# FFN gate and up tiles as seven half products per pair, down projection into eight banks, low parts of these weights on GpSimd

## The chip, the cores and the metric

The kernel runs on one core of one Trainium2 chip. The metric is the device time of one execution in microseconds (us); the median of three runs is compared. TensorE multiplies, VectorE, ScalarE and GpSimd work on SBUF tensors of 128 partitions (VectorE and ScalarE also on PSUM, which TensorE writes), and SyncE issues the DMAs. Engines wait for each other by semaphores.

## The reference

Several blocks with 1024 tokens and 1024 features run one after the other: a mixed layer (gated linear attention and latent attention), cross attention, a gated FFN, an even layer (SSD and convolution) and an odd one (differential attention). The change touches the FFN alone and the order of the projection in front of it. In the FFN, `h` is 1024 x 1024, gate and up weights are 1024 x 2816, the down weight is 2816 x 1024, all in float32:

```python
h = h + xo.reshape(b, s, XA_HEADS * XA_HEAD_DIM) @ xa_w_o[l]

fn = rms_norm(h, norm_ffn[l])
g = fn @ ffn_w_gate[l]
g_pad = jnp.pad(g, ((0, 0), (CONV_W - 1, 0), (0, 0)))
cw = ffn_conv_w[l]
g_conv = ffn_conv_b[l] + sum(cw[i] * g_pad[:, i:i + s] for i in range(CONV_W))
h = h + (jax.nn.silu(g_conv) * (fn @ ffn_w_up[l])) @ ffn_w_down[l]
```

## The kernel before

Activations lie transposed: features on partitions, tokens along the free dimension, so `k.h` is `[128, 8, 1024]`. All weights come as a stream of tiles of 128 x 1024 (eight 128 x 128 blocks for one group of 128 outputs). SyncE loads tile n into `w_raw[n % 2]` (L169). GpSimd splits it: `w_hi` is the tile rounded to the matmul's format (the cast, L187), `w_lo` is the rest (the subtraction, L189). Activations are split in the same way into `x_hi` (ScalarE) and `x_lo` (VectorE). One product of a block is then three matmuls (L194 to L196): hi x hi, lo x hi, hi x lo, each for 512 tokens. `linear_tile` does a whole tile: 2 halves of tokens x 8 blocks x 3 = 48 matmuls into one of the two PSUM accumulators `acc[n % 2]`.

`block_ffn` begins with the eight tiles of `xa_o` (four blocks each, 24 matmuls); VectorE adds each to `k.h` (L1872), ScalarE and VectorE split the row times its gain (L1754, L1758) and sum its squares (L233, L241). The norm's root is multiplied in behind the matmuls. Then come three parts of 8, 7 and 7 pairs, each pair a gate tile and an up tile. Per pair VectorE multiplies the gate tile by the root (L1893), runs the three convolution steps (L1895 to L1897), ScalarE applies silu (L1859), VectorE multiplies with the up tile (L1900) and the root (L1902), and the product is split (L1862, L1904). Behind the pairs of a part, eight down tiles with 7 or 8 blocks each are added to `k.h`. At the end the squares for the next norm are summed and `k.h` is stored.

GpSimd splits tile n when tile n - 2 is multiplied; SyncE loads tile n when tile n - 2 is split. All queues are in program order.

## Time and profile before

| | us |
|---|---|
| median of 3 runs (lowest, highest) | 3129.27 (3122.78, 3131.1) |
| profiled execution, span | 3128.7 |
| TensorE busy, matmuls | 3009.2 (16083) |
| VectorE busy | 1890.9 |
| ScalarE busy | 956.7 |
| GpSimd busy | 809.2 |

The FFN block runs from 753 to 1535 us of the span. Spans and medians differ by 0.6 us, so the profiled execution stands for the timed ones. A line's mean mixes its cases; minimum, median and maximum tell them apart, and a timeline tells which instruction lay beside which.

### The profile page before, as it was taken

To read this page: it belongs to the slowest core of one execution; us is meant where nothing else is said; L and a number is where in the kernel's file an instruction comes from. 1 tells how busy PE (TensorE), PEld (TensorE's weight loads), DVE (VectorE), ACT (ScalarE), POOL (GpSimd) and SP (SyncE) were. 2 spreads that over 40 slices of the span, in tenths; PEclk is the share of its full clock that TensorE was granted. 3 is DMA by queue.
4 is the path that set the end of the run, shared out by engine and by line. 5 is a ranking of instruction groups with operands and counts; after the bars stand their busy time and mean duration, and the time that the engine had idled before them with its cause. 6 is when DMAs were issued, how large, how long until landed. Compare 5 with 4: busy or idle time off the path is not lost. (4 is left out here: it accounts for less than half of the span.)

```text
span 3128.7 us, 40065 instructions
## 1 busy us (share of the span) xinstructions
PE 3009.2 (96%) x16083; PEld 2442.2 (78%) x16083; DVE 1890.9 (60%) x2779; ACT 956.7 (31%) x1846; POOL 809.2 (26%) x466
## 2 busy tenths in 40 slices
PE   8999999899999999999999999998999999999888
PEld 6778888777788888888777878786777787777767
DVE  5334676625653254254579898989634367777774
ACT  3232455224210000011333334344212344444431
POOL 3221000432433333333223323232232212211111
PEclk9999999999999999999999999999999999999999
DMA  3012000111111111112211212123332100010021
GB/s 136 28 34 98 14 1 15 43 52 37 58 48 53 47 47 54 51 50 67 87 41 48 74 48 81 41 81 119 108 104 68 41 28 28 28 34 28 9 80 68
DMA packets 49281, 170.37 MB, mean 54 GB/s; under 512 B 5200, under 2 KB 5472, under 8 KB 48224
## 3 DMA queue, kind: packets, MB, share of 16 engines
q1 hardware_dynamic: 49120, 168.15, 15.9%
q8 instruction: 110, 1.80, 0.2%
q14 instruction: 51, 0.42, 0.0%
HBM read 145.06 MB, written 23.07 MB: 54 GB/s over the span
## 5 line engine op out<-in xcount | busy, mean ns | idle before, releaser
L194 PE MATMUL acc<-x_hi,w_hi 128*128 128x512 f32 x2048 | 825.7, 403 | 27.5 <-DVE x_lo L810 10.5
L187 POOL CAST w_hi<-w_raw 128x1024 fp32r<-128x1024 f32 x217 | 241.6, 1113 | 2263.4 <-PE acc L196 1356.3
L196 PE MATMUL acc<-x_hi,w_lo 128*128 128x512 f32 x2048 | 802.1, 392 | 0.0
L195 PE MATMUL acc<-x_lo,w_hi 128*128 128x512 f32 x2048 | 801.7, 391 | 0.0
L189 POOL TENSOR_TENSOR w_lo<-w_raw,w_hi 128x1024 fp32r<-128x1024 f32 x217 | 547.3, 2522 | 17.4
L194 PEld LDWEIGHTS acc<-x_hi,w_hi 128*128 128x128 f32 x2048 | 387.3, 189 | 118.4 <-issue 16.6
L196 PEld LDWEIGHTS acc<-x_hi,w_lo 128*128 128x128 f32 x2048 | 386.8, 189 | 82.8
L195 PEld LDWEIGHTS acc<-x_lo,w_hi 128*128 128x128 f32 x2048 | 387.8, 189 | 77.8 <-issue 2.4
L2574 DVE SCALAR_TENSOR_TENSOR acc<-ev_upad,cols,acc 128x1024 f32<-128x1024 f32 x232 | 298.6, 1287 | 5.7
L194 PE MATMUL aux<-x_hi,w_hi 128*128 128x512 f32 x464 | 196.2, 423 | 0.7 <-POOL w_lo L189 0.7
L196 PE MATMUL aux<-x_hi,w_lo 128*128 128x512 f32 x464 | 182.3, 393 | 0.0
L195 PE MATMUL aux<-x_lo,w_hi 128*128 128x512 f32 x464 | 181.3, 391 | 0.0
L1872 DVE TENSOR_TENSOR h<-h,acc 128x1024 f32<-128x1024 f32 x32 | 39.0, 1219 | 187.8 <-PE acc L196 187.8
L1859 ACT ACTIVATE ffn_conv<-ffn_conv 128x1024 f32<-128x1024 f32 x22 | 23.3, 1061 | 413.6 <-DVE ffn_conv L1897 413.6
L194 PE MATMUL acc<-g_hi,w_hi 128*128 128x512 f32 x352 | 136.9, 389 | 0.0
L195 PE MATMUL acc<-g_lo,w_hi 128*128 128x512 f32 x352 | 136.9, 389 | 0.0
L196 PE MATMUL acc<-g_hi,w_lo 128*128 128x512 f32 x352 | 136.9, 389 | 0.0
L3294 DVE TENSOR_REDUCE diff_st<-acc 128x1 f32<-128x256 f32 (+7 forms) x128 | 96.1, 751 | 59.2 <-PE acc L3405 59.1
L3171 ACT ACTIVATE diff_e<-acc,diff_st 128x256 f32<-128x256 f32 (+7 forms) x128 | 94.4, 741 | 116.7 <-DVE diff_st L3295 114.7
L196 PEld LDWEIGHTS aux<-x_hi,w_lo 128*128 128x128 f32 x464 | 87.1, 188 | 19.6
L194 PEld LDWEIGHTS aux<-x_hi,w_hi 128*128 128x128 f32 x464 | 87.6, 189 | 14.3 <-POOL w_lo L189 1.5
L195 PEld LDWEIGHTS aux<-x_lo,w_hi 128*128 128x128 f32 x464 | 87.9, 189 | 12.5
(514 smaller groups left out, 5016.6 us busy)
## 6 DMA issues: line engine op xcount, KB each, us to landing
w_raw<-in_stream SPq DMA_DIRECT2D x217, 512.0 KB, 3.5
h<-in_x SPq DMA_DIRECT2D x16, 512.0 KB, 8.8
spill_h<-h SPq DMA_DIRECT2D x8, 512.0 KB, 5.4
spill<-ev_zst SPq DMA_DIRECT2D x8, 512.0 KB, 3.9
h_even<-spill_h SPq DMA_DIRECT2D x8, 512.0 KB, 11.6
ev_bz<-spill SPq DMA_DIRECT2D x8, 512.0 KB, 3.5
spill_h<-h_even SPq DMA_DIRECT2D x8, 512.0 KB, 5.3
h<-spill_h SPq DMA_DIRECT2D x8, 512.0 KB, 4.4
```

What stands on the lines that cost most here:

```text
L187: pool.tensor_copy(k.w_hi[slot][:], k.w_raw[slot][:]).then_inc(k.w_split, 1)
L189: pool.tensor_tensor(k.w_lo[slot][:], k.w_raw[slot][:], k.w_hi[slot][:].bitcast(F32), ALU.subtract).then_inc(k.w_split, 1)
L194: pe.matmul(out, w_hi, x_hi, start=start, stop=False)
L195: pe.matmul(out, w_hi, x_lo, start=False, stop=False)
L196: return pe.matmul(out, w_lo, x_hi, start=False, stop=stop)
L1859: act.activation(conv[:], conv[:], ACT.Silu).then_inc(s["silued"], 1)
L1872: dve.tensor_tensor(h, h, acc[:, n % 2, :], ALU.add).then_inc(summed, 1)
L2574: ins = dve.scalar_tensor_tensor(uc[:, j, :] if c == CONF_K - 1 else U, src, w, U, ALU.mult, ALU.add)
L3171: act.activation(e[:, t % 2, m, 0:n], acc[:, m, 0:n], ACT.Exp, scale=scale, bias=stat(t, m), accum_out=stat(t, 2 + m)).then_inc(s["exped"], 1)
L3294: step(dve.tensor_reduce(stat(t, 4 + m), acc[:, m, 0:n], AX, ALU.max))
```

## The change

Each pair of a gate tile G and an up tile U is computed by Strassen's scheme in Winograd's form. The eight feature blocks are cut in two halves of four (rows q and q + 4 of `k.h`), the tokens in two halves of 512. The weight has the four quarters G and U times first and second feature half. Seven products ("units", i = 0 to 6), each 4 blocks x 3 = 12 matmuls of 512 tokens, replace the eight of a pair. GpSimd forms four sums of weight quarters (`gu_s1` to `gu_s4`) per pair; the operands on the activation side (X11, X21, X22 and the sums T1 to T4, each split in hi and lo) are made once, at the start. A unit's weight takes one of eight slots (four in `w_hi`, `w_lo`, four in `gu_ring`), free when the unit eight before is multiplied. For the first eight units GpSimd makes high and low part, later ScalarE makes the high part and GpSimd every low part.

Three products share one bank in turn: ScalarE copies a bank's intermediate sum to SBUF (`keep`) before the next product adds to it, and VectorE adds the copies to other banks (`evict`), giving both halves of the gate tile and of the up tile. All pairs are done first, alternately in the four banks of `aux` and of `acc`; the products go to DRAM (`spill_g`), as does `k.h` (`spill_f`), whose place the odd pairs' raw weights, the copies and the convolution use. Then the down projection runs in 22 tiles of 48 matmuls: four outputs at a time in all eight banks, over eleven groups of two product tiles, read back twice from DRAM.

GpSimd's queue in the FFN, before, in the pairs (`w_hi0` and `w_hi1` are the two slots):

```order
L1811 UNCONDITIONAL_BRANCH
L187 CAST w_hi1<-w_raw1 128x1024
L189 TENSOR_TENSOR w_lo1<-w_raw1,w_hi1 128x1024
L187 CAST w_hi0<-w_raw0 128x1024
L189 TENSOR_TENSOR w_lo0<-w_raw0,w_hi0 128x1024
```

And now, pair 2 whole:

```order
L2034 TENSOR_TENSOR gu_s1_7234<-w_raw1 128x512
L2034 TENSOR_TENSOR gu_s2_7235<-gu_s1_7234,w_raw0 128x512
L2050 TENSOR_TENSOR gu_ring_7232<-w_raw0,gu_ring_7232 128x512
L2050 TENSOR_TENSOR gu_ring_7232<-gu_s1_7234,gu_ring_7232 128x512
L2050 TENSOR_TENSOR w_lo0<-gu_s2_7235,w_hi0 128x512
L2050 TENSOR_TENSOR w_lo1<-w_raw0,w_hi1 128x512
L2034 TENSOR_TENSOR gu_s3_7236<-w_raw0,w_raw1 128x512
L2050 TENSOR_TENSOR w_lo1<-gu_s3_7236,w_hi1 128x512
L2034 TENSOR_TENSOR gu_s4_7237<-w_raw0,gu_s2_7235 128x512
L2050 TENSOR_TENSOR w_lo0<-gu_s4_7237,w_hi0 128x512
L2050 TENSOR_TENSOR gu_ring_7232<-w_raw1,gu_ring_7232 128x512
```

A pair had two casts and two subtractions of 1024 columns; it has eleven two-input operations of 512, two of them right behind the sum from which ScalarE must first make the high part.

VectorE behind the last tile of xa_o, before:

```order
L1758 SCALAR_TENSOR_TENSOR x3_lo_7219<-h,cols,x3_hi_7218 128x1024
L241 TENSOR_TENSOR ffn_sum_7224<-ffn_sum_7224,ffn_sq0_7222 128x1024
L1758 SCALAR_TENSOR_TENSOR x3_lo_7219<-h,cols,x3_hi_7218 128x1024
L241 TENSOR_TENSOR ffn_sum_7224<-ffn_sum_7224,ffn_sq1_7223 128x1024
L1883 MEMSET ffn_gate_7225 128x2
```

And now (T1 to T3 are the operand sums; `h<-h` rows form them in place):

```order
L2309 TENSOR_TENSOR h<-h,acc 128x1024
L2303 TENSOR_TENSOR u_X11_lo_7221<-h,u_X11_hi_7220 128x512
L2282 TENSOR_TENSOR h<-h 128x512
L2317 TENSOR_TENSOR fn_sum_7239<-fn_sum_7239,fn_sq_7238 128x1024
L2303 TENSOR_TENSOR u_T1_lo_7223<-h,u_T1_hi_7222 128x512
L2294 SCALAR_TENSOR_TENSOR h<-h,cols 128x512
L2286 SCALAR_TENSOR_TENSOR h<-h,cols 128x512
L2300 SCALAR_TENSOR_TENSOR u_X21_lo_7227<-h,cols,u_X21_hi_7226 128x512
L2303 TENSOR_TENSOR u_T2_lo_7225<-h,u_T2_hi_7224 128x512
L2294 SCALAR_TENSOR_TENSOR h<-h,cols 128x512
L2288 SCALAR_TENSOR_TENSOR h<-h,cols 128x512 x2
L2303 TENSOR_TENSOR u_T3_lo_7229<-h,u_T3_hi_7228 128x512
```

The one split and one sum of squares that were left became a chain of some twenty operations of 512 columns, and the third product's and fifth product's operands stand at its end.

ScalarE at the same place and up to the first pairs, before:

```order
L1754 ACTIVATE x3_hi_7218<-h,cols 128x1024
L233 ACTIVATE ffn_sq1_7223<-h 128x1024
L1769 ACTIVATE ffn_root_7227<-aux,eps 128x1024
L1771 ACTIVATE ffn_root_7227<-ffn_root_7227 128x1024
L1857 UNCONDITIONAL_BRANCH
L1857 ISA
L1859 ACT_TABLE_LOAD
L1859 ACTIVATE ffn_conv_7226<-ffn_conv_7226 128x1024
```

And now (`gu_first` is the copy of product 0, `h<-aux` and the later `h<-acc` are the other copies):

```order
L2179 ACTIVATE u_T3_hi_7228<-h 128x512 x2
L2207 ACTIVATE gu_first_7233<-aux 128x512
L2179 ACTIVATE u_T3_hi_7228<-h 128x512 x2
L2177 ACTIVATE u_X22_hi_7218<-h,cols 128x512 x4
L2207 ACTIVATE h<-aux 128x512 x2
L2179 ACTIVATE u_T4_hi_7230<-h 128x512 x4
L2193 ACTIVATE w_hi0<-gu_s1_7234 128x512
L2193 ACTIVATE w_hi1<-gu_s2_7235 128x512
L2229 ACTIVATE ffn_root_7240<-acc,eps 128x1024
L2231 ACTIVATE ffn_root_7240<-ffn_root_7240 128x1024
L2193 ACTIVATE w_hi1<-h 128x512
L2193 ACTIVATE w_hi0<-gu_s3_7236 128x512
```

The copy of product 0 stands behind two high parts of T3; the first copy of pair 1 stands behind the rows above, with high parts of units 8 to 14.

The core of the diff; lines that only go are in the functions above:

```diff
+def added_product3(pe, out, w_hi, w_lo, x_hi, x_lo, stop):
+    pe.matmul(out, w_hi, x_hi, start=False, stop=False, skip_group_check=True)
+    pe.matmul(out, w_hi, x_lo, start=False, stop=False, skip_group_check=True)
+    return pe.matmul(out, w_lo, x_hi, start=False, stop=stop, skip_group_check=True)
...
+N_UNITS = 7 * FT
+UNIT_SLOT = [(0, 2, 3, 1, 4, 5, 6, 7)[u % 8] for u in range(N_UNITS)]
+UNIT_AFTER = [u - 8 for u in range(N_UNITS)]
+for _u in (N_UNITS - 2, N_UNITS - 1):
+    UNIT_SLOT[_u], UNIT_AFTER[_u] = UNIT_SLOT[_u - 4], _u - 4
+POOL_LOWS = N_UNITS
+POOL_HIGHS = 8
...
+    PRODUCTS = (("X11", 0), ("T1", 1), ("T2", 0), ("X21", 2), ("T3", 0), ("X22", 1), ("T4", 0))
...
+    def source(u):
+        p, i = divmod(u, 7)
+        return {0: raw(p, 0), 1: sums[0][:], 2: sums[1][:], 3: raw(p, 1), 4: sums[2][:], 5: sums[3][:], 6: raw(p, 3)}[i]
...
+    def wait_slot_free(eng, u):
+        if u >= 8:
+            eng.wait_ge(s["product"], UNIT_AFTER[u] + 1)
+        elif UNIT_SLOT[u] < 2:
+            eng.wait_ge(k.lin_done, wb - 1)
+        else:
+            eng.wait_ge(k.lin_done, wb)
+        if u == 7:
+            eng.wait_ge(s["evicted"], EVICTED["C11", 0])
...
+            def reload_products(m):
+                mm = m % FD
+                if m == 0:
+                    wait_product(sp, FT - 1, 2)
+                if m >= 2:
+                    sp.wait_ge(s["g_lo"], 2 * (m - 1))
+                else:
+                    sp.wait_ge(s["g_out0"], 16 * 2)
+                    sp.wait_ge(s["g_out1"], 16 * 2)
+                sp.dma_start(stage[m % 2][:], k.spill_g[:, 2 * mm:2 * mm + 2, :]).then_inc(s[f"g_back{m % 2}"], 16)
...
+                x, y, op = {1: (raw(p, 2), raw(p, 3), ALU.add), 2: (sums[0][:], raw(p, 0), ALU.subtract),
+                            3: (raw(p, 0), raw(p, 2), ALU.subtract), 4: (raw(p, 1), sums[1][:], ALU.subtract)}[i]
+                pool.tensor_tensor(sums[i - 1][:], x, y, op).then_inc(s["summed_w"], 1)
...
+            high(0)
+            low(0)
+            add(0, 1)
+            add(0, 2)
+            for u in (3, 1, 2):
+                high(u)
+                low(u)
+            add(0, 3)
+            high(4)
+            low(4)
+            add(0, 4)
+            for u in (5, 6, 7):
+                high(u)
+                low(u)
+            add(1, 1)
+            add(1, 2)
+            for u in (8, 9, 10):
+                low(u)
+            add(1, 3)
+            low(11)
+            add(1, 4)
+            low(12)
+            low(13)
+            for p in range(2, FT):
+                add(p, 1)
+                add(p, 2)
+                for u in range(4):
+                    low(7 * p + u)
+                add(p, 3)
+                low(7 * p + 4)
+                add(p, 4)
+                low(7 * p + 5)
+                low(7 * p + 6)
+            wait_product(pool, FT - 1, 0)
+            stream_splits(k, pool, da, end + 1)
...
+            def multiply(p, i):
+                u, (name, b) = 7 * p + i, PRODUCTS[i]
+                x_hi, x_lo = units[name]
+                w_hi, w_lo = slot_views(u)
+                wait_low(pe, u)
+                if i == 0 and p == 1:
+                    pe.wait_ge(s["root"], 1)
+                    pe.wait_ge(k.acc_free[1], wb // 2)
+                if i == 0 and p >= 2:
+                    pe.wait_ge(s["done"], p - 1)
+                if i in (2, 5, 4):
+                    pe.wait_ge(s["kept"], KEPT[{2: 0, 5: 1, 4: 2}[i], p])
+                if i == 6:
+                    pe.wait_ge(s["evicted"], EVICTED["C22", p])
+                opens = i in (0, 1, 3)
+                for q in range(4):
+                    if p == 0:
+                        wait_x_vec(pe, "lo", name, q)
+                    w = slice(q * P, (q + 1) * P)
+                    if opens:
+                        mm = product3(pe, bank(p, b), w_hi[:, w], w_lo[:, w], x_hi[:, q, :], x_lo[:, q, :], q == 0, q == 3)
+                    else:
+                        mm = added_product3(pe, bank(p, b), w_hi[:, w], w_lo[:, w], x_hi[:, q, :], x_lo[:, q, :], q == 3)
+                mm.then_inc(s["product"], 1)
...
+            for p in range(FT):
+                for i in range(7):
+                    multiply(p, i)
+                    if p == 0 and i == 3:
+                        pe.wait_ge(s["sq_sum"], KD - 1)
+                        pe.wait_ge(k.acc_free[0], wb // 2)
+                        for c in (0, HALF):
+                            mm = pe.matmul(acc[:, 0, c:c + HALF], k.ones, total_sq[:, c:c + HALF], start=True, stop=True)
+                        mm.then_inc(s["total"], 1)
+            for m in range(2 * FD):
+                n = da + m
+                slot, mm_ = n % 2, m % FD
+                for o in range(4):
+                    if m == 0 and o == 0:
+                        pe.wait_ge(s["done"], FT - 1)
+                    if m == 0 and o == 2:
+                        pe.wait_ge(s["evicted"], EVICTED["C11", FT - 1])
+                    if m == 0 and o == 3:
+                        pe.wait_ge(s["done"], FT)
+                    if m == FD:
+                        pe.wait_ge(s["out_added"], o + 1)
+                    for c in range(2):
+                        cols = slice(c * HALF, (c + 1) * HALF)
+                        for kk in range(2):
+                            if o == 0 and c == 0:
+                                pe.wait_ge(s["g_lo"], 2 * m + kk + 1)
+                            w = slice((2 * o + kk) * P, (2 * o + kk + 1) * P)
+                            last = product3(pe, outs[o][:, cols], k.w_hi[slot][:, w], k.w_lo[slot][:, w],
+                                            g_hi[m % 3][:, kk, cols], g_lo[m % 3][:, kk, cols],
+                                            mm_ == 0 and kk == 0, mm_ == FD - 1 and kk == 1)
+                    if o == 3:
+                        last.then_inc(k.lin_done, 1)
+                    elif mm_ == FD - 1:
+                        last.then_inc(s["out_done"], 1)
...
+            def keep(p, i):
+                wait_product(act, p, i)
+                if p:
+                    act.wait_ge(s["evicted"], EVICTED[("C11", "C22", "C12")[i], p - 1])
+                elif i:
+                    wait_x_vec(act, "lo", "T3", 2)
+                if p == 0 and i == 0:
+                    dst = first_copy[:]
+                    act.wait_ge(k.lin_done, wb)
+                else:
+                    dst = kept[i]
+                act.activation(dst, bank(p, (0, 1, 0)[i]), ACT.Copy).then_inc(s["kept"], 1)
...
+            x_ops(("hi", "T2", 3), ("hi", "T3", 0), ("hi", "T3", 1))
+            keep(0, 0)
+            x_ops(("hi", "T3", 2), ("hi", "T3", 3), *(("hi", "X22", q) for q in range(4)))
+            keep(0, 2)
+            keep(0, 1)
+            x_ops(*(("hi", "T4", q) for q in range(4)))
+            high(8)
+            high(9)
+            act.wait_ge(s["total"], 1)
+            act.activation(root[:], acc[:, 0, :], ACT.Ln, scale=1.0 / D, bias=k.eps[:, 0:1]).then_inc(s["root"], 1)
+            act.wait_ge(s["root"], 1)
+            act.activation(root[:], root[:], ACT.Exp, scale=-0.5).then_inc(s["root"], 1)
+            for u in range(10, 15):
+                high(u)
...
+            for p in range(1, FT):
+                for i in range(7):
+                    if i < 3:
+                        keep(p, i)
+                    if i == 2:
+                        silu(p - 1)
+                    for u in order.get(7 * p + i, ()):
+                        high(u)
+                    if p == FT - 1 and i == 4:
+                        g_high(0)
+                    if p == FT - 1 and i == 6:
+                        g_high(1)
...
+            def rooted(p):
+                dve.wait_ge(s["evicted"], EVICTED["C12", p])
+                dve.wait_ge(s["root"], 2)
+                step(dve.tensor_tensor(gate[:, 2:SEQ + 2], gate[:, 2:SEQ + 2], root[:], ALU.mult), wait=False)
...
+            def product(p):
+                dve.wait_ge(s["silued"], p + 1)
+                wait_product(dve, p, 6)
+                first, second = convs[p % 2][:, 0:HALF], convs[p % 2][:, HALF:SEQ]
+                step(dve.tensor_tensor(first, first, bank(p, 0), ALU.mult), wait=False)
+                step(dve.tensor_tensor(second, second, up, ALU.mult), wait=False)
+            def product_root(p):
+                step.wait()
+                dve.tensor_tensor(convs[p % 2][:], convs[p % 2][:], root[:], ALU.mult).then_inc(s["done"], 1)
...
+            for p in range(1, FT):
+                for i in range(7):
+                    if i == 0:
+                        rooted(p - 1)
+                    elif i == 1:
+                        conv_first(p - 1)
+                    elif i == 2:
+                        conv_last(p - 1)
+                    elif i == 3:
+                        evict("C11", p)
+                    elif i == 4:
+                        evict("C22", p)
+                        product_root(p - 1)
+                    elif i == 5:
+                        evict("C12", p)
+                    if i == 3:
+                        product(p - 1)
+                        step.wait()
+                    if p == FT - 1 and i == 5:
+                        g_low(0)
+            rooted(FT - 1)
+            conv_first(FT - 1)
+            conv_last(FT - 1)
+            product(FT - 1)
+            product_root(FT - 1)
+            g_low(1)
```

## Rows read from the trace of the kernel before

**Rows 1.** The page of the profile: its first line, and part 1, busy time by engine.

```profile
span 3128.7 us, 40065 instructions
...
PE 3009.2 (96%) x16083; PEld 2442.2 (78%) x16083; DVE 1890.9 (60%) x2779; ACT 956.7 (31%) x1846; POOL 809.2 (26%) x466
```

**Rows 2.** View of stretches: PE, PEld, DVE, ACT, POOL busy (count), clock, DMA, GB/s.

```profile
1200.00:1425.00 225.00, 225.00 (x994) 186.38 (x993) 92.50 (x57) 13.79 (x13) 75.05 (x44) 1.00 0.15 49
```

**Rows 3.** Waits of TensorE in the FFN block, 753 to 1535 us: total, times, longest.

```profile
PE aux L342 <- PEq L3429: 2.5, 1, 2.5
PE acc L194 <- DVE x_lo L1758: 1.6, 1, 1.6
```

**Rows 4.** Groups of instructions by line, same stretch: busy us, mean ns, idle before.

```profile
L189 POOL TENSOR_TENSOR w_lo<-w_raw,w_hi 128x1024 fp32r<-128x1024 f32 x77 | 185.1, 2404 | 6.1
```

**Rows 5.** Timeline, GpSimd and then VectorE, 1389 to 1396 us: start us, duration us.

```profile
1390.40 2.39 POOL L189 TENSOR_TENSOR w_lo<-w_raw,w_hi 128x1024 fp32r<-128x1024 f32 x1
...
1390.68 2.66 DVE L1895 TENSOR_SCALAR ffn_conv<-ffn_gate,cols 128x1024 f32<-128x1024 f32 x1 [0.27 <-DVE ffn_gate L1893]
```

**Rows 6.** Line L2111, GpSimd: minimum, median, maximum ns of one.

```profile
L2111 POOL TENSOR_TENSOR ev_xde<-ev_xtok,ev_tab x28: 607/618/1122, 1644.8 to 2143.5; 128x256 f32<-128x256 f32 x28
```

**Rows 7.** Timeline of GpSimd, instructions queued one behind the other, 667 to 672 us.

```profile
666.96 2.38 POOL L189 TENSOR_TENSOR w_lo<-w_raw,w_hi 128x1024 fp32r<-128x1024 f32 x1
669.29 1.04 POOL L187 CAST w_hi<-w_raw 128x1024 fp32r<-128x1024 f32 x1
670.40 2.41 POOL L189 TENSOR_TENSOR w_lo<-w_raw,w_hi 128x1024 fp32r<-128x1024 f32 x1
```

**Rows 8.** Groups by line, whole span, VectorE and then ScalarE.

```profile
L366 DVE TENSOR_TENSOR x_lo<-ev_scratch,x_hi 128x512 fp32r<-128x512 f32 x16 | 11.0, 686 | 0.1
...
L2372 ACT ACTIVATE ev_zst<-acc 128x512 f32<-128x512 f32 x32 | 19.0, 597 | 100.9 <-PE acc L196 100.9
...
L360 ACT ACTIVATE x_hi<-ev_scratch 128x512 fp32r<-128x512 f32 x16 | 10.1, 632 | 11.2 <-DVE ev_scratch L373 11.1
...
L1754 ACT ACTIVATE x_hi<-h,cols 128x1024 fp32r<-128x1024 f32 x8 | 9.2, 1154 | 27.0 <-DVE h L1872 26.9
```

**Rows 9.** Tile ffn_conv: minimum, median, maximum ns of its instructions.

```profile
L1895 DVE TENSOR_SCALAR ffn_conv<-ffn_gate,cols x22: 812/2660/2664, 816.6 to 1434.2; 128x1024 f32<-128x1024 f32 x22
...
L1900 DVE TENSOR_TENSOR ffn_conv<-ffn_conv,acc x22: 1220/1222/1223, 823.5 to 1443.8; 128x1024 f32<-128x1024 f32 x22
L1902 DVE TENSOR_TENSOR ffn_conv<-ffn_conv,ffn_root x22: 1224/3344/3357, 824.8 to 1445.0; 128x1024 f32<-128x1024 f32 x22
```

**Rows 10.** Timeline, GpSimd and then VectorE, 932 to 938 us.

```profile
933.74 3.31 POOL L189 TENSOR_TENSOR w_lo<-w_raw,w_hi 128x1024 fp32r<-128x1024 f32 x1
...
933.56 1.22 DVE L1902 TENSOR_TENSOR ffn_conv<-ffn_conv,ffn_root 128x1024 f32<-128x1024 f32 x1
```

**Rows 11.** DMA issues by line: count, KB each, median us from issue to landing.

```profile
spill_h<-h SPq DMA_DIRECT2D x8, 512.0 KB, 5.4
...
out<-h SPq DMA_DIRECT2D x8, 512.0 KB, 2.6
...
mem<-in_mem SPq DMA_DIRECT2D x1, 1024.0 KB, 5.3
```

**Rows 12.** View of stretches, around an idle of TensorE from 2283.6 to 2288.9 us.

```profile
2281.00:2283.60 2.60, 2.60 (x12) 1.86 (x10) 2.47 (x4) 2.20 (x2) 0.00 (x0) 1.00 0.89 336
2288.90:2293.70 4.80, 4.77 (x11) 3.81 (x12) 1.05 (x1) 0.00 (x0) 4.32 (x2) 0.50 0.33 109
2293.70:2298.50 4.80, 4.80 (x22) 3.92 (x21) 0.00 (x0) 0.00 (x0) 0.00 (x0) 1.00 0.33 113
```

**Rows 13.** Timeline of TensorE behind the end of xa_o.

```profile
801.69 0.39 PE L196 MATMUL acc<-x_hi,w_lo 128*128 128x512 f32 x1
803.64 0.50 PE L194 MATMUL acc<-x_hi,w_hi 128*128 128x512 f32 x1 [1.56 <-DVE x_lo L1758]
...
810.58 1.88 PE L1764 MATMUL aux<-ffn_sum,mats 128*128 128x512 f32 x4
```

More of the change, by code:

```diff
@@ L1793, in block_ffn @@
-    late = LateNorm(k, "fn", COLS["norm_ffn"], x_hi, x_lo, squares, root[:], k.aux)
-    k.squares = EarlySquares(k, "even")
-    reloaded, stored, summed = k.residual_sems
-    base, k.residuals = k.residuals * KD, k.residuals + 1 + len(FFN_PARTS)
-    names = "padded conved chain silued producted hi lo".split()
-    s = {n: k.own(f"ffn_{n}") for n in names}
-    acc = k.acc
+    da, end = STREAM["ffn_down"]
+    o_hi, o_lo = k.x_hi, k.x_lo
+    names = ("added sq_done sq_sum total root h_out0 h_out1 h_out2 h_out3 h_out4 h_out5 h_out6 h_out7 x_act x_vec gate_in0 gate_in1 up_in0 up_in1 summed_w w_act w_pool_hi w_pool_lo w_vec "
+             "product kept evicted padded chain conved silued done g_out0 g_out1 g_back0 g_back1 g_hi g_lo out_done h_back out_added").split()
@@ L1800, in block_ffn, with bank, wait_product @@
+    keeps = [(0, 0), (2, 0), (1, 0)] + [(i, p) for p in range(1, FT) for i in range(3)]
+    KEPT = {key: n + 1 for n, key in enumerate(keeps)}
+    EVICTED = {key: n + 1 for n, key in enumerate(evictions)}
+    def bank(p, i):
+        if p % 2:
+            return acc[:, i // 2, i % 2 * HALF:(i % 2 + 1) * HALF]
+        return aux[:, i * HALF:(i + 1) * HALF]
+    def wait_product(eng, p, i):
+        eng.wait_ge(s["product"], 7 * p + i + 1)
     with k.nc.Block() as block:
@@ L1815, in _ @@
+            low(12)
+            low(13)
+            for p in range(2, FT):
+                add(p, 1)
[9 more added lines that the diff above has]
+            stream_splits(k, pool, da, end + 1)
         @block.tensor
         def _(pe):
[L1817 to L1818 removed]
@@ L1879, in _ @@
+            for m in range(2, 2 * FD):
+                g_low(m)
+                if m == FD + 1:
+                    for j in range(4):
+                        add_out(j)
+                        if j:
+                            squares.add(dve, j)
+            for j in range(4, KD):
+                add_out(j)
+                if j > 4:
                     squares.add(dve, j - 1)
-            late.low(dve, KD - 1)
             squares.add(dve, KD - 1)
-            late.wait_root(dve)
-            dve.memset(gate[:, 0:2], 0.0).then_inc(s["padded"], 1)
@@ L1910, in _ @@
-            k.squares.add(dve, KD - 1)
+            for slot in range(2):
+                dve.sem_inc(k.acc_free[slot], FD)
     k.release()
```

512 lines of the change are left out of this document (386 added, 126 removed).

## The prediction

> **What bounds the kernel now.** First the top of the page [rows 1]: TensorE is busy in 3009.2 of 3128.7 us, no other engine in more than 60%. The median of the three runs is 3129.3, so 0.6 us lie around the span; the sum is made on 3128.7 and 0.6 is added at the end. A matmul's record (0.39 us) overlaps the next, so its price is read from a stretch without waits: 994 matmuls in 225.0 us [rows 2], 0.2264 us each. Then the waits of TensorE over the whole FFN block, 753 to 1535 us [rows 3]: 1.6 us at the block's start, 2.5 at its end, nothing between. So this block is as long as its matmuls are many. GpSimd makes 77 low parts in it, 2404 ns each [rows 4], and mostly waits. The gain is a count; what must be worked out is whether GpSimd, VectorE and ScalarE can feed fewer matmuls.
>
> **Matmuls removed.** Before, a pair of gate and up tiles is 2 x 8 x 2 x 3 = 96 matmuls; now 7 products of 12 are 84. Over 22 pairs that is 2112 - 1848 = 264 fewer, 264 x 0.2264 = 59.8 us, all on the path. The down projection keeps 22 x 48 = 1056, xa_o its 192. A pair now takes TensorE 84 x 0.2264 = 19.0 us, one product 2.72.
>
> **A settled pair on GpSimd and VectorE.** Four sums and seven low parts of 128x512 go to GpSimd per pair. Its two-input operation takes 2.39 us for 1024 columns [rows 5] and 0.61 for 256 [rows 6], so 1.20 for 512. Queued behind another it starts 0.05 early, and 0.07 late when it needs the one before [rows 7]: 1.15 or 1.27. Two low parts (of sums 3 and 4) follow their sum at once and wait for ScalarE's high part in between, 0.63 [rows 8], some 0.75 idle each. Uncontended: 8 x 1.15 + 1.27 + 2 x 1.95 = 14.4 us per pair.
>
> The two engines take turns, though. A VectorE operation that began inside GpSimd's TENSOR_TENSOR ended 0.55 us after it (TENSOR_SCALAR, 1390.68 + 2.66 against 1390.40 + 2.39) [rows 5]; its minimum is 0.81 and its median 2.66, the multiplication of two SBUF tensors goes from 1.22 to 3.34 and reading one from PSUM never changes, 1.22 [rows 9]. GpSimd waits too: where VectorE got its turn first, TENSOR_TENSOR ended 2.27 after it and took 3.31 [rows 10]. A turn of VectorE is thus 1.22 - 0.14 = 1.08 for 1024 columns of two SBUF inputs, 0.55 for 512 or for TENSOR_SCALAR. Per pair VectorE needs six: root, TENSOR_SCALAR, two convolution steps, the second product half, the last root: 4 x 1.08 + 2 x 0.55 = 5.4. GpSimd's operation after a turn takes 1.08 instead of 1.15, so the turns add 5.4 - 0.4 = 5.0: 19.4 us, or 17.9 if they fall into its two idle gaps. Against 19.0 that is 0 to 0.4 over in each of some 20 pairs, 0 to 8 us; I take 2, as there is mostly an operation waiting when a gap comes. VectorE itself: six waits of at most 1.1, 5.4 of turns, four half evictions of 0.69 [rows 8]: under 17 us, in time for TensorE's next use of each bank. ScalarE has some 8 us per pair.
>
> The Trainium skill, "SBUF — State Buffer", section "Who interferes with whom", says that a VectorE instruction with two SBUF inputs contends with a GpSimd instruction that reads SBUF, and that the loser is blocked for the whole instruction. The trace agrees (0.81 against 2.66). It speaks against this change, which loads both engines more; taken literally, with each instruction's full time as the turn, it gives the slow rival below.
>
> **The start.** T = 0 is the end of xa_o's last tile. Row 3 of h, added one tile earlier (about -3.7), must be stored before ScalarE scales it in place; a store lands after 2.6 to 5.4 us [rows 11], I take 3.5. With 1.15 for the scaling and 0.63 for a high part [rows 8], the last X11 part is ready at 1.8. From here VectorE has ten turns of 0.55 and one of 1.08 up to the second T3 difference, GpSimd at the same time seven two-input operations and four casts (0.45, half of 1.04 less the 0.07): 6.6 + 7 x 1.08 + 1.8 = 16.0, so 17.8. ScalarE copies product 0 out of its bank (0.60 [rows 8]) only behind that difference's high part: 19.1, and product 2 adds to that bank. TensorE has done products 0 and 1 and idled 7 us. After an idle of 5.3 us the trace shows the lower level, 1.2 GHz, for 4.80 us, with 11 matmuls against 22 at the higher [rows 12]: 2.4 us. Products 2, 3, the sum of squares (1.9, as now [rows 13]) and product 4: 19.1 + 2.4 + 3 x 2.72 + 1.9 = 31.6. Then a chain: evictions of C22 and C11 (33.1), GpSimd's high and low part of unit 7 (34.9), which had held up its queue, two sums (37.4), ScalarE's high part and the first root step (39.2), which product 7 waits for. Product 9 waits in turn for a copy that ScalarE does behind the highs of units 12 to 14, and these wait for sum 4: from 37.4 two lows, a wait for the root and high 10, low, sum, 0.75, low, sum, four VectorE turns between: 48.6, and 51.2 on ScalarE. Five products and 2.4 for the clock: 67.2. Work in this stretch is 14 x 2.72 + 1.9 = 40.0, so 27.2 are lost, against 1.7 now [rows 13]: **+25.5**. If no turns are lost the same chain gives +12; with full durations as turns and a 5.4 us store, +34. I take 25.5 since each engine is shown blocked by the other [rows 5, 10].
>
> **The end of gate and up.** VectorE splits the first reloaded product (2 x 1.22) ahead of the last pair's root, convolution and product: 1.22 + 0.81 + 2 x 1.28 + 1.06 + 2 x 0.69 + 1.22 and waits, so the last product's banks are free 10.2 us after product 6. TensorE comes to its fourth output after 8.2. The third reloaded pair needs the last store (2.6 to 5.4) and a 1024 KB load (5.3 [rows 11]) and two splits; it meets TensorE's third tile at about 23.5. 0 to 4 us; I take 2.1. The transfers themselves (1.5 MB per 10.9 us) are hidden: at 89% DMA share the trace moves 336 GB/s [rows 12]. Cover gone, each late load would cost its 5.3 us.
>
> **Sum.** 3128.7 - 59.8 + 25.5 + 2.1 + 2.0 = 3098.5, + 0.6 = **3099**.
>
> **Rivals.** *Cheap start*: few turns collide, +12 instead of +25.5: 3086. For it: 0.55 and 1.08 are short; against: at the start both engines have long queues. *Dear turns*: a settled pair takes 20 us, +20: 3117 (up to 1.4 per pair, 3125). For it: two of VectorE's medians are already the blocked ones [rows 9], with GpSimd at a third of its time; against: a turn shortens the operation behind it [rows 10]. *Slower than before*: turns exclude each other with full durations. Per pair GpSimd 11 x 1.27 + 1.5 = 15.5 and VectorE 2 x 1.22 + 0.81 + 2 x 1.28 + 0.69 + about 0.1 = 6.6: 22.1 us, +3.1 in 20 pairs, 3099 - 2 + 62 = 3159. It decides from 20.6 us per pair on, where 59.8 is used up. Against: the turns that the trace shows are shorter [rows 5, 10].
>
> **How the numbers follow.** Forecast 0.53, cheap start 0.12, dear turns 0.22, full turns 0.13. The likeliest is 3099. The range leaves out the slow rival and some of the tails: 3076 to 3134. 0.3% (9.4 us) is about what a measurement of this kernel can tell from no change. Faster by more, below 3119.9: the first two and two thirds of dear turns, 0.80; within: 0.08; slower: 0.12.
>
> **What would show it.** TensorE's idle in the first two pairs about 25 us, in two gaps, released by ScalarE's copies (kept halves) at products 2 and 9 and by low parts; after that products at 19.0 us a pair with hardly a wait. VectorE's medians for root and convolution steps between 1.2 and 2.3 us. If TensorE waits for GpSimd's low parts in every pair, the turns are dearer than I have them; if its first gap is under 3 us, the start is cheaper. A wait for loads in the down projection would make me wrong in the part I cost at nothing.

## The result, and the profile after

The changed kernel takes 3099.3 us (median of 4 runs, 3098.0 to 3099.9) against 3128.9 for the kernel before on the same chip (4 runs, 3122.8 to 3131.1): 0.9909 of the time, 95% interval 0.9895 to 0.9923. That is faster by more than 0.3%. The top of the page after, which answers to [rows 1]:

```profile
span 3098.1 us, 40180 instructions
...
PE 2956.6 (95%) x15819; PEld 2395.5 (77%) x15819; DVE 1967.3 (64%) x2909; ACT 1103.5 (36%) x2097; POOL 1034.4 (33%) x624
```

TensorE has 264 matmuls fewer. From the first matmul of xa_o to the first of the sum for the next norm the block took 770.5 us before and takes 740.1 now, 30.4 less; the span is 30.6 shorter, so the rest of the program hardly counts. The waits of TensorE, 753 to 1500 us (total, times, longest), answer to [rows 3]:

```profile
PE acc L249 <- ACT h L2207: 6.2, 1, 6.2
PE aux L242 <- POOL w_lo L2050: 6.1, 1, 6.1
PE aux L249 <- issue: 4.0, 1, 4.0
PE acc L242 <- POOL w_lo L2050: 2.6, 1, 2.6
...
PE aux L242 <- DVE g_lo L2397: 2.1, 1, 2.1
...
PE aux L242 <- DVE u_X_lo L2303: 1.2, 1, 1.2
```

With T as in the prediction (801.4 us here), the matmuls that waited started as follows: product 0's last part at T + 3.6, product 1 at T + 10.6 (low part of unit 1), product 2 at T + 19.4 (ScalarE's copy ended 0.1 us before; the profile calls this wait "issue"), product 7 at T + 40.2, product 9 at T + 52.1, and the first down tile. The view counts idle time from the end of a matmul's record, which overlaps the next start. Counted from when the next matmul could have started, the gaps are 1.4, 6.2, 4.1, 2.7, 6.4 and 2.3 us, and gaps are counted so below. Nothing waits in 20 settled pairs. The view of stretches, columns as in [rows 2], shows the start, then three pieces that hold matmuls at the lower level of the clock (two in the start, one in the down projection), then eleven settled pairs (11 x 84 = 924 matmuls, 19.0 us a pair):

```profile
801.00:868.00 67.00, 46.97 (x173) 36.09 (x172) 46.68 (x43) 25.70 (x39) 50.72 (x37) 0.85 0.20 70
819.00:826.20 7.20, 5.37 (x13) 4.29 (x14) 7.20 (x6) 2.93 (x6) 6.90 (x6) 0.53 0.15 55
849.00:856.00 7.00, 2.47 (x6) 2.02 (x7) 1.08 (x1) 2.43 (x5) 6.00 (x5) 0.58 0.03 5
1252.90:1256.30 3.40, 3.40 (x9) 2.69 (x9) 3.22 (x4) 0.00 (x0) 0.00 (x0) 0.50 0.00 0
1000.00:1209.00 209.00, 209.00 (x924) 173.12 (x923) 135.34 (x110) 75.14 (x121) 189.82 (x121) 1.00 0.23 83
```

GpSimd's waits between 868 and 1209 us, 18 pairs:

```profile
POOL w_lo L2050 <- ACT w_hi L2193: 14.9, 20, 0.7
POOL gu_ring L2050 <- ACT gu_ring L2193: 11.9, 16, 0.7
POOL gu_s L2034 <- POOL gu_s L2034: 4.6, 18, 0.3
```

It never waits for TensorE. 189.82 us for 11 pairs is 17.3 per pair, and the waits are 31.4 / 18 = 1.74: 19.0 in sum, as for TensorE. Whether GpSimd follows TensorE or is itself full could not be read from this and became a question for the runs. What took its time, by line and tile (minimum, median, maximum ns), and VectorE beside it, answering to [rows 9]:

```profile
L2050 POOL TENSOR_TENSOR w_lo<-gu_s,w_hi x36: 1286/1492/1942, 869.0 to 1207.4; 128x512 fp32r<-128x512 f32 x36
```

```profile
L2368 DVE TENSOR_SCALAR ffn_conv<-ffn_gate,cols x22: 812/1594/1670, 844.0 to 1253.8; 128x1024 f32<-128x1024 f32 x22
L2369 DVE SCALAR_TENSOR_TENSOR ffn_conv<-ffn_gate,cols,ffn_conv x22: 1283/2192/2196, 845.7 to 1254.7; 128x1024 f32<-128x1024 f32 x22
```

The largest gap is the one at product 9. On ScalarE's timeline (start, duration, idle before), its copy out of product 7's bank (L2207) comes only behind three high parts, the first of which waited 3.77 us for sum 4:

```profile
851.23 0.63 ACT L2193 ACTIVATE gu_ring<-gu_s 128x512 fp32r<-128x512 f32 x1 [3.77 <-POOL gu_s L2034]
851.77 0.61 ACT L2193 ACTIVATE gu_ring<-h 128x512 fp32r<-128x512 f32 x1
852.29 0.61 ACT L2193 ACTIVATE gu_ring<-w_raw 128x512 fp32r<-128x512 f32 x1
852.81 0.58 ACT L2207 ACTIVATE h<-acc 128x512 f32<-128x512 f32 x1
```

At the end of gate and up, on VectorE and GpSimd, the two splits of the first reloaded product take 4.77 us where two at 1.22 would take 2.44. They lie beside GpSimd's split of the second down tile, which is stretched too (3.23 against 2.39 [rows 5]):

```profile
1247.79 4.77 DVE L2397 TENSOR_TENSOR g_lo<-g_stage,g_hi 128x1024 fp32r<-128x1024 f32 x2
...
1246.13 2.04 POOL L235 CAST w_hi<-w_raw 128x1024 fp32r<-128x1024 f32 x1
1248.25 3.23 POOL L237 TENSOR_TENSOR w_lo<-w_raw,w_hi 128x1024 fp32r<-128x1024 f32 x1
```

The reloads of the down projection (5.9 us from issue to landing, 22 of them) are not among TensorE's waits, so the part costed at nothing held.

### The profile page after: what moved, and what is told of

The parts are those of the page before. It is cut to its first block and busy times, and to the rows that moved or that the text cites. A ratio compares the mean times of both kernels' runs of the same rounds, so it can differ in the third digit from the quotient of the medians.

```text
span 3098.1 us, 40180 instructions
## 1 busy us (share of the span) xinstructions
PE 2956.6 (95%) x15819; PEld 2395.5 (77%) x15819; DVE 1967.3 (64%) x2909; ACT 1103.5 (36%) x2097; POOL 1034.4 (33%) x624
## 5 line engine op out<-in xcount | busy, mean ns | idle before, releaser
L242 PE MATMUL acc<-x_hi,w_hi 128*128 128x512 f32 x1344 | 550.6, 410 | 27.2 <-DVE x_lo L865 11.8
L244 PE MATMUL acc<-x_hi,w_lo 128*128 128x512 f32 x1344 | 528.0, 393 | 0.0
L243 PE MATMUL acc<-x_lo,w_hi 128*128 128x512 f32 x1344 | 527.5, 392 | 0.0
L237 POOL TENSOR_TENSOR w_lo<-w_raw,w_hi 128x1024 fp32r<-128x1024 f32 x164 | 430.1, 2623 | 13.1
L242 PEld LDWEIGHTS acc<-x_hi,w_hi 128*128 128x128 f32 x1344 | 254.8, 190 | 91.6 <-issue 16.4
L244 PEld LDWEIGHTS acc<-x_hi,w_lo 128*128 128x128 f32 x1344 | 254.3, 189 | 55.3
L243 PEld LDWEIGHTS acc<-x_lo,w_hi 128*128 128x128 f32 x1344 | 255.1, 190 | 49.6 <-issue 2.2
L2397 DVE TENSOR_TENSOR g_lo<-g_stage,g_hi 128x1024 fp32r<-128x1024 f32 x44 | 82.0, 1903 | 115.0 <-ACT g_hi L2245 115.0
L1403 PE MATMUL aux<-mla_v,mla_pT 128*128 128x64 f32 x576 | 75.6, 267 | 3.8 <-DVE mla_pT L1523 2.3
L1403 PEld LDWEIGHTS aux<-mla_v,mla_pT 128*128 128x128 f32 x576 | 72.2, 192 | 5.3 <-DVE mla_pT L1523 3.3
```

What stands on the lines that cost most here:

```text
L237: pool.tensor_tensor(k.w_lo[slot][:], k.w_raw[slot][:], k.w_hi[slot][:].bitcast(F32), ALU.subtract).then_inc(k.w_split, 1)
L242: pe.matmul(out, w_hi, x_hi, start=start, stop=False)
L243: pe.matmul(out, w_hi, x_lo, start=False, stop=False)
L244: return pe.matmul(out, w_lo, x_hi, start=False, stop=stop)
L1403: mm = pe.matmul(aux[:, 3 * HALF + t * MLA_V:3 * HALF + (t + 1) * MLA_V], pT[:, i % 2, j * P:(j + 1) * P], vt[h % 2][:, kb, :], start=kb = ...
L2397: dve.tensor_tensor(g_lo[m % 3][:, kk, :], stage[m % 2][:, kk, :], g_hi[m % 3][:, kk, :].bitcast(F32), ALU.subtract).then_inc(s["g_lo"], 1)
```

## The experiments

Each run is an edit of the changed kernel; all but b2 and b4 (four executions each) were executed once. From the traces come the length of the block, the begin of pair 2 and the length of a settled pair (mean of pairs 4 to 20). Five runs with the same start (e6, s1, s2, s3, s5) begin pair 2 at T + 66.3 to 67.7, so differences below about 1.4 us in the start tell nothing.

| run | block, us | pair 2 at T + | settled pair |
|---|---|---|---|
| the changed kernel | 740.1 | 67.4 | 19.04 |
| e1_copy_early | 738.8 | 66.8 | 19.04 |
| e2_first_copy | 740.2 | 68.2 | 19.04 |
| e3_pool_order | 738.0 | 66.0 | 19.04 |
| e6_end_split | 738.7 | 66.7 | 19.04 |
| a1_copies_first | 740.0 | 66.8 | 19.04 |
| b2_all | 738.5 | 65.3 | 19.04 |
| b4_queues | 730.2 | 57.3 | 19.04 |
| s1_low_twice | 760.5 | 67.7 | 20.15 |
| s2_two_lows_twice | 796.3 | 66.6 | 22.04 |
| s3_66_matmuls | 731.8 | 66.3 | 18.85 |
| s5_66_no_root | 702.0 | 67.0 | 17.27 |
| s4_96_matmuls | 792.9 | 69.2 | 21.76 |

**What a pair costs.**

```diff
-                for q in range(4):
+                for q in (0, 1, 2, 0, 1, 2, 3, 3) if i == 6 else range(4):
```

> The seventh product's matmuls run twice (24 instead of 12), so a pair has 96 matmuls again, all else as in the changed kernel. It measures the price of the matmuls alone. Theory A (a pair is as long as its matmuls): settled pairs take 96 x 0.2267 = 21.76 us, the block is 22 x 2.72 = 59.8 us longer, less up to 2.7 where product 6 of pair 0 runs into the wait of product 7: 57 to 60, and the kernel is at about 3157, slower than the kernel before by the cost of the new start and end. Rival (part of the pair's time is waits that more matmuls would cover): less than 50.

Settled pairs take 21.76, 2.72 more: the price of twelve matmuls, to the digit. The block is 52.8 us longer, which neither theory had (57 to 60, or under 50): of 59.8, 3.6 went into waits of the start and 3.4 into the one at the end (the stretch from the first down matmul on took 245.0 instead of 248.4). Both are waits that more matmuls cover.

```diff
-                for q in range(4):
+                for q in range(3 if p >= 2 and i in (4, 6) else 0, 4):
```

> Leaves out nine of the twelve matmuls of products 4 and 6 (T3 and T4) in pairs 2 to 21: 66 matmuls per pair, 14.96 us of TensorE instead of 19.04. All else runs as before, so this measures what GpSimd, VectorE and ScalarE need for a pair when TensorE does not set the pace. If TensorE alone counted, the block would be 20 x 4.08 = 82 us shorter. Theory A (turns: 17.9 to 19.4 by my sum, 19.0 at most by the settled pairs): the lead is used up, then pairs take 17.5 to 19.0 us, TensorE waits for low parts in every pair, and the block is 10 to 40 us shorter. Theory B (GpSimd has time to spare): pairs of 15 to 16.5 us, 55 to 82 us shorter.

18.85 us a pair, theory A. The view of stretches has ten pairs in 188.5 us:

```profile
1000.00:1188.50 188.50, 159.77 (x662) 120.74 (x660) 131.98 (x101) 64.90 (x111) 171.08 (x110) 1.00 0.23 84
```

GpSimd waits here for nothing but its own sums and ScalarE's high parts of them (17.5 us in ten pairs), so its queue alone is within 0.19 us of TensorE's 19.04. The next two runs make it longer.

```diff
+                if u in again:
+                    pool.tensor_tensor(slot_views(u)[1], source(u), ...).then_inc(s["again"], 1)
+                    pool.wait_ge(s["again"], again.index(u) + 1)
```

> One edit: in pairs 2 to 21 GpSimd makes the low part of the fourth product's weights twice, one more two-input operation of 512 columns per pair (about 1.3 us and 0.1 for the wait between the two; up to 0.7 more if it falls beside VectorE). In the changed kernel GpSimd's queue never waits for TensorE in a settled pair: 17.3 us of work and 1.7 of waits for ScalarE's high parts, 19.04 in all, as long as TensorE's 84 matmuls, while each low part is ready 10.3 us or more ahead of its product. Theory A (GpSimd alone needs 17.9 to 19.0 per pair and the lead pays for a deficit first): a pair of GpSimd takes 19.3 to 20.4, the lead of 10.3 us pays for the first pairs, and the block is 0 to 17 us longer; TensorE waits only in the late pairs, if at all. Theory B (GpSimd has time to spare and merely follows TensorE): nothing moves. Theory C (GpSimd is the bound already, without lead): 20 x 1.4 = 28 us longer.

> As the run with one low part made twice, but two per pair (first and fourth product). Theory A: a pair of GpSimd takes 20.6 to 21.8 us, 1.6 to 2.8 over TensorE's; 20 pairs give 32 to 56, less the lead of 10.3: 21 to 45 us longer, with TensorE waiting for low parts from pair 6 to 9 on. Theory B: under 5 us. Theory C: 56 us. The second doubled part should cost its full 1.4 us x 20 = 28 us more than the first one, whatever the first one cost.

One more operation: 20.15 per pair, which is 18.85 + 1.30, and 20.3 us in all. There is no lead to pay from: already the step from pair 3 to 4 is 20.2. Two more: 22.04 in the mean (pairs of 24.3 and 19.5 in turn), and 56.2 us, theory C's size. The second operation thus cost 35.9 us where 28 were expected; why it cost more than the first is open. My theory A was wrong about the lead. The trace of s1 shows why low parts 10 us ahead are no reserve. TensorE, ScalarE and GpSimd at one of its waits:

```profile
1057.08 0.47 PE L249 MATMUL acc<-u_T_hi,w_hi 128*128 128x512 f32 x1 [0.54 <-POOL gu_ring L2055]
```

```profile
1055.82 0.63 ACT L2198 ACTIVATE gu_ring<-gu_s 128x512 fp32r<-128x512 f32 x1 [0.43 <-POOL gu_s L2034]
1056.36 0.58 ACT L2212 ACTIVATE h<-acc 128x512 f32<-128x512 f32 x1
```

```profile
1054.50 1.29 POOL L2034 TENSOR_TENSOR gu_s<-gu_s,w_raw 128x512 f32<-128x512 f32 x1 [0.26 <-POOL gu_s L2034]
```

The profile names a low part, but the product starts 0.14 us after ScalarE's copy ended (1056.94). The copy stood behind the high part for the next pair's second sum, which GpSimd ended at 1055.79. TensorE thus waits, through ScalarE's queue, for sums of weights that it needs a pair later.

```diff
...
+                cols = 1 if p else SEQ
-                dve.tensor_tensor(convs[p % 2][:], convs[p % 2][:], root[:], ALU.mult)
+                dve.tensor_tensor(convs[p % 2][:, 0:cols], convs[p % 2][:, 0:cols], root[:, 0:cols], ALU.mult)
```

> As the run with 66 matmuls per pair, where GpSimd's queue set a pair at 18.85 us; here VectorE's two multiplications by the norm's root work on one column instead of 1024 from pair 1 on, so two of its six turns with GpSimd are gone, and nothing of GpSimd's own work. My sum has a turn at 1.08 us, with GpSimd's next operation 0.07 shorter: two of them, 2.0 us. Theory A (turns as in the sum): 16.8 to 16.9 us per pair, block 38 to 40 us shorter than with 66 matmuls and the root. Theory B (GpSimd's pace is its own operations and the hand-overs to ScalarE): 18.8, nothing moves. Theory C (the loser waits for the other's whole duration, 1.22 each): 16.3 to 16.4.

17.27: two operations of VectorE less give GpSimd 1.58 us back, 0.79 each, while its waits stay at 1.8 per pair. So turns lengthen its pairs, but one costs 0.79 in the mean, not the 1.01 of my sum nor the 1.22 of a whole operation. The Trainium skill, "SBUF — State Buffer", section "Who interferes with whom", says that a VectorE instruction with two SBUF inputs contends with GpSimd's reads, and, of VectorE's two-port modes, that whoever issues first has the shared ports for the whole instruction. That the two engines block each other this case shows: 1.22 against 3.34 for two SBUF inputs [rows 9] (the 0.81 against 2.66 that the prediction sets beside the page is a TENSOR_SCALAR, which reads one tensor and two columns). A price of the whole duration it does not show; but 0.79 is a mean of two operations, and in s3 one of them, the root, runs over 0.74 us in which GpSimd waits for ScalarE anyway.

**The start, gate by gate.**

```diff
-            for u in range(10, 15):
+            high(10)
+            keep(1, 0)
+            for u in range(11, 15):
...
```

> One edit to the changed kernel: ScalarE copies product 7 out of its bank behind the high part of unit 10, no longer behind those of units 11 to 14, two of which wait for a sum by GpSimd. Theory A (the wait of 6.2 us at product 9 is ScalarE's queue position, nothing else): product 9 starts when product 8 ends, 6 us earlier (about 847.2 instead of 853.5 in the trace, relative to the same start of xa_o), and since every low part of pair 1 is ready by 854.5 the whole gain stays: the FFN block is 6 to 8 us shorter (the 1.6 us at the lower clock behind the gap may go too). Theory B (the start is limited by how much GpSimd and VectorE have to do, and one wait only stands for the next): products 10 to 12 or pair 2 then wait for low parts, and the block is shorter by less than 2 us.

The wait at product 9 was gone, and 4.4 us stood at product 11 instead. Theory A fell in its size, and theory B's low parts were not what was missing. The cause was the same again: product 11 needs a copy that ScalarE made behind the high parts for the first two sums of pair 2.

```diff
-            x_ops(("hi", "T2", 3), ("hi", "T3", 0), ("hi", "T3", 1))
+            x_ops(("hi", "T2", 3))
             keep(0, 0)
...
```

> One edit: ScalarE copies product 0 out of its bank ahead of the high parts of T3, not behind the second of them. Product 2 then waits only for product 1 and should start at about T + 15.3 instead of T + 19.4. Theory A: the gap at product 2 is worth far less than its 4.1 us, because product 4 needs T3's low parts from VectorE (the last at T + 25.9) and the copy behind the X22 high parts (T + 27.2): product 4 moves from T + 28.9 to about T + 27.3, VectorE's evictions, which stand behind its last T4 low part (T + 30.9), hardly move, and product 7 gains about 1 us or less; block shorter by 0 to 1.5 us. Theory B' (each gap is a price of its own): block shorter by 4 us.

As in theory A, the gap moved from product 2 to product 4 (4.1 us), and nothing is gained. What released product 4 was again a copy. ScalarE's (the first of the two `h<-aux`) ended at 822.90, behind the four high parts of X22; T3's low parts, on VectorE, had ended 1.3 us earlier. ScalarE, VectorE and TensorE:

```profile
819.88 2.54 ACT L2177 ACTIVATE u_X_hi<-h,cols 128x512 fp32r<-128x512 f32 x4
822.33 1.05 ACT L2207 ACTIVATE h<-aux 128x512 f32<-128x512 f32 x2
...
819.23 2.35 DVE L2303 TENSOR_TENSOR u_T_lo<-h,u_T_hi 128x512 fp32r<-128x512 f32 x2
...
823.00 0.76 PE L249 MATMUL aux<-u_T_hi,gu_ring 128*128 128x512 f32 x1 [3.79 <-issue]
```

```diff
...
-            for u in (5, 6, 7):
+            for u in (5, 6):
...
+            low(8)
+            low(9)
+            high(7)
+            low(7)
+            low(10)
```

> One edit: GpSimd makes the first two sums of pair 1 and the low parts of units 8 and 9 ahead of the high and low part of unit 7; the latter wait for an eviction and held up everything behind them from T + 24.7 to T + 33.7. Theory A (GpSimd stood idle for 9 us behind a wait that the next work did not need): product 7 starts behind product 6 or behind its own low part at T + 35.7 to 37.5 instead of T + 40.2, sums 3 and 4 of pair 1 come about 8 us earlier, ScalarE's copy for product 9 with them, and product 9 starts at about T + 43 to 44 instead of T + 52.1: block shorter by 7 to 10 us. Theory B (the turns of GpSimd and VectorE set the pace): the two sums now collide with VectorE's T4 low parts and evictions, product 7 gains its 2.7 us at most and the block is shorter by less than 4 us.

Theory B at this place: the sums and low parts stretched two of VectorE's T4 low parts to 1.78 us, product 6 waited 1.3, and unit 7's low part (2.2 us, beside VectorE) let product 7 start at T + 39.8 instead of 40.2. Product 9 came at T + 49.5, still behind ScalarE's queue.

```diff
-            for u in range(10, 15):
+            high(10)
+            keep(1, 0)
+            high(11)
+            keep(1, 1)
+            keep(1, 2)
+            for u in range(12, 15):
...
```

> ScalarE's queue alone is reordered: in pair 1 all three copies out of the banks stand ahead of the high parts that wait for sum 4 of pair 1 and for the sums of pair 2, and in the later pairs the high parts for the next pair's first two sums stand behind the third copy instead of behind the first and the second. Theory A (in the run where only product 7's copy came earlier, the wait went to product 11, whose copy stood behind a high part that waits for the first sum of pair 2: the same cause once more): no wait at products 9 and 11; with the low parts of that run (product 11's at T + 46.8, product 12's at T + 51.1) pair 1 ends at T + 59 to 61 instead of T + 67.4, pair 2 finds its low parts 4 us ahead, settled pairs stay at 19.04, and the block is 6 to 8 us shorter. Theory B (GpSimd's low parts are next in line): a wait for low parts in pair 1 or 2 takes more than half of it back, under 3.5 us. If the three copies delay high parts that GpSimd needs, settled pairs become longer than 19.04 and the kernel slower: up to 0.6 us per pair, 12 in all.

Products 9 and 11 did not wait, product 13 waited 5.6 us. Neither theory named the cause. The timelines of VectorE and ScalarE:

```profile
857.61 0.69 DVE L2386 TENSOR_TENSOR ffn_conv<-ffn_conv,aux 128x512 f32<-128x512 f32 x1 [6.92 <-ACT ffn_conv L2254]
858.22 1.78 DVE L2387 TENSOR_TENSOR ffn_conv<-ffn_conv,h 128x512 f32<-128x512 f32 x1
860.04 0.69 DVE L2358 TENSOR_TENSOR h<-h,acc 128x512 f32<-128x512 f32 x1
```

```profile
854.58 0.63 ACT L2193 ACTIVATE w_hi<-gu_s 128x512 fp32r<-128x512 f32 x1 [0.92 <-POOL gu_s L2034]
855.23 1.28 ACT L2254 ACT_TABLE_LOAD   x1
856.52 1.06 ACT L2254 ACTIVATE ffn_conv<-ffn_conv 128x1024 f32<-128x1024 f32 x1
```

Product 13 waits for an eviction (L2358), this for pair 0's product, this for silu, and silu for the same queue. All three gates, at products 9, 11 and 13, are one cause: ScalarE's instructions run in the order of its queue, and high parts for the next pair stand ahead of what TensorE needs now.

```diff
...
+            high(3)
+            low(3)
             add(0, 1)
             add(0, 2)
-            for u in (3, 1, 2):
+            for u in (1, 2):
...
```

> The reordered queue of ScalarE, and with it the three other edits of the start: product 0's copy ahead of T3's high parts, the first sums of pair 1 and the low parts of units 8 and 9 ahead of unit 7 on GpSimd, and unit 3's high and low part ahead of the first two sums of pair 0. Theory A: product 1 starts at about T + 7.5 (its low part came behind unit 3's), product 7 at T + 38 to 40 (VectorE's evictions bind it), product 9 without a wait, pair 1 ends at T + 57 to 59: the block is 8.5 to 11 us shorter than in the changed kernel, 3088 to 3091 in all if the clock elsewhere falls alike. Theory B (turns bind the start): as much as the reordered ScalarE queue alone gives, plus 1 at most.

This joins a1, e2 and e3 with the edit shown. Product 1 came at T + 8.4, product 4 waited 7.9 us (for the copy behind X22's high parts, as in e2), product 7 came at T + 39.3, and product 13 again waited (4.9 us, the same silu). The block is 1.6 us shorter, theory B's size, but not for its cause. The kernel takes 3097.0 us, 0.9907 (0.9891 to 0.9924): not to be told from the changed kernel.

```diff
...
+                low(7 * p)
                 add(p, 2)
...
+                keep(p, 1)
+                if p == 1:
+                    high(12)
+                    high(13)
+                    silu(0)
+                keep(p, 2)
...
+                    for i in range(4):
+                        high(7 * p + 7 + i)
...
```

> All of the start's edits of the run before, and the rest of ScalarE's queue put in the order in which TensorE needs it. In the run before, product 13 waited for an eviction that stood on VectorE behind pair 0's product, and this behind its silu, which stood in ScalarE's queue behind the high parts that wait for the first sums of pair 2. Now the silu of pair 0 stands ahead of the third copy, and in every pair the copies and the silu stand ahead of the high parts that wait for sums not needed before them; GpSimd makes a low part that needs no sum between each sum and the low part made from it, so the hand-over to ScalarE (0.74 us, twice per pair, and 0.26) is covered. Theory A (the second gap of the start is ScalarE's queue, wherever it shows): no wait in pair 1, pair 2 starts at T + 57 to 59 instead of T + 67.4, settled pairs 19.04 without waits, block 8 to 11 us shorter than in the changed kernel, some 3089 in all. Theory B (low parts by GpSimd are next in line, with the lead that the old order forced on it gone): waits for low parts in pairs 2 to 5 take it back, block shorter by less than 3 us. Slower than the changed kernel if settled pairs exceed 19.04: each 0.1 us per pair costs 2 us.

3085.6 us, 0.9859 of the kernel before (0.9842 to 0.9875), which beats both kernels. Pair 2 begins 10.2 us earlier and the block is 9.9 shorter, theory A's size. Pair 1 waits 0.5 us in all; apart from that only the early waits (the first two rows are products 4 and 1) and the one at the end are left:

```profile
PE aux L249 <- ACT h L2215: 6.9, 1, 6.9
PE aux L242 <- POOL w_lo L2051: 3.4, 1, 3.4
...
PE aux L242 <- DVE g_lo L2414: 2.3, 1, 2.3
```

Of the 10.2 us, 8.0 lie between b2 and b4. GpSimd's order in pairs 0 and 1 is the same in both, so these are ScalarE's order. The other 2.2 came with b2, where GpSimd's order changed too. From pair 2 on b4 changes both queues; what each does there was not run apart, and a settled pair takes 19.04 either way.

**The end.**

```diff
-            stream_splits(k, pool, da, end + 1)
+            stream_splits(k, pool, da, da + 1)
+            pool.wait_ge(s["g_lo"], 2)
+            stream_splits(k, pool, da + 1, end + 1)
```

> One edit: GpSimd splits the second down tile only after VectorE has made the low parts of the first reloaded product. In the changed kernel one of these two takes 1.46 and the other 3.39 us instead of 1.22, beside GpSimd's subtraction of 1024 columns (3.23 us), and TensorE waits 2.3 us for it behind the first three matmuls of the down projection. Theory A (turns with that one subtraction): both take 1.22, the wait is nearly gone (0 to 0.3 us), and the block is shorter by 2 to 4 us, less a new wait of up to 1 us at the fourth output. Theory B (the reload or ScalarE's high part sets it): the wait stays above 2 us. The second down tile is needed 10.9 us later and its split takes 3.5, so nothing else should wait.

The two splits took 2.35 us together and TensorE did not wait for them, as in theory A. But GpSimd's split now fell beside a convolution step of the last pair, and the fourth output waited for that pair's product. VectorE, then TensorE:

```profile
1246.37 2.35 DVE L2399 TENSOR_TENSOR g_lo<-g_stage,g_hi 128x1024 fp32r<-128x1024 f32 x2
...
1251.33 3.30 DVE L2371 SCALAR_TENSOR_TENSOR ffn_conv<-ffn_gate,cols,ffn_conv 128x1024 f32<-128x1024 f32 x1
```

```profile
1259.68 0.50 PE L242 MATMUL acc<-g_hi,w_hi 128*128 128x512 f32 x1 [3.12 <-DVE ffn_conv L2386]
```

From the first down matmul on the stretch takes 247.8 instead of 248.4. The wait moved and grew past the 1 us that was allowed for it; delaying the split behind the convolution as well was not tried.

## Why the prediction came out as it did

**Matmuls removed**, -59.8: held. The count is 264 lower, and s4 prices twelve matmuls at 2.72 us.

**The start**, +25.5: the sum held, its parts in places not. Pair 2 begins at T + 67.4 where I had 67.2, so 27.4 us are lost for 27.2. I had one idle of 7 us ahead of product 2. My own times leave 13.7 there (19.1 less two products of 2.72), so the 7 contradicts my sum, and the sum was right. The trace has 13.7 as well: 1.4 in product 0, 6.2 ahead of product 1 (its low part stands behind two sums and unit 3 in GpSimd's queue), 2.0 as product 1 ran at the lower level of the clock (granted 0.50 from 812 to 816 us), and 4.1 ahead of product 2. Product 7 came at T + 40.2 for 39.2, 0.1 us behind ScalarE's first root step, as in my chain (the profile names a low part, but the last one that this product needs had ended at 837.06):

```profile
840.40 1.10 ACT L2229 ACTIVATE ffn_root<-acc,eps 128x1024 f32<-128x1024 f32 x1
...
841.60 0.47 PE L242 MATMUL acc<-u_X_hi,gu_ring 128*128 128x512 f32 x1 [2.58 <-POOL w_lo L2050]
```

Product 9 came at T + 52.1 for 51.2, for the reason given. The lower clock that I put behind both idles, 2.4 each, cost 2.5 in product 2 and 1.7 in product 9.

**Settled pairs**, +2.0: mis-sized; it is 0. I had 17.9 to 19.4 us for GpSimd and took a value on the far side of 19.0, as there would mostly be an operation waiting when a gap comes. Alone it needs 18.85 (s3). Two errors lie in this, one against the other. An operation takes 1.29 us where I scaled to 1.20: 11 x 0.09 = 1.0 more. And the turns cost less: queued operations overlap by some 0.04, so 17.3 - 11 x 1.25 leaves about 3.5 per pair instead of 5.0. The trace shows where most of the 1.5 went. In a settled pair the two multiplications by the root (VectorE, 1.22 and 1.92 us) run over the two stretches of 0.74 us in which GpSimd waits for a high part, and its operations behind them take 1.93 and 1.49 instead of 1.29: 0.84 more in all, where I had 2.0.

```profile
1055.10 1.93 POOL L2050 TENSOR_TENSOR w_lo<-gu_s,w_hi 128x512 fp32r<-128x512 f32 x1 [0.74 <-ACT w_hi L2193]
1059.03 1.49 POOL L2050 TENSOR_TENSOR w_lo<-gu_s,w_hi 128x512 fp32r<-128x512 f32 x1 [0.74 <-ACT w_hi L2193]
...
1054.66 1.22 DVE L2384 TENSOR_TENSOR ffn_conv<-ffn_conv,ffn_root 128x1024 f32<-128x1024 f32 x1
1057.45 1.92 DVE L2361 TENSOR_TENSOR ffn_gate<-ffn_gate,ffn_root 128x1024 f32<-128x1024 f32 x1
```

So it was much the case of my 17.9, turns in the gaps, with dearer operations: 17.9 + 1.0 = 18.9, as measured. That it stays under TensorE's 19.04 is luck: with the turns outside the gaps my sum, so corrected, gives an estimate of 20.4. Full turns (22.1 us) did not come, as s3 shows. That the bound was near is shown too: 1.3 us more on GpSimd cost 20.3 us, two thirds of the change's gain.

**The end of gate and up**, +2.1: the wrong wait. I had two splits at 1.22 each and the fourth output late. The splits took 4.77 beside GpSimd, so the first tile waited, 2.3 us, and 1.4 more went with the lower clock behind it (nine matmuls in 3.4 us at a granted 0.50; by s4 the two cost 3.4 together). The wait that I had named does not show behind this one. In e6 it came to 3.1, but 2.0 of these are the convolution step that the moved split stretched from 1.28 to 3.30. The transfers, costed at nothing, cost nothing.

Together the block was to be 30.2 us shorter and is 30.4. So close a hit is luck as well: a term too large by 2.0 stood against one too small by 1.3.
